# Weight slots chosen afresh in every range of a projection, with an unused option for separate output buffers

**Profile.** The page is one execution under the profiler, slowest core; times in us unless marked ns, Lnnn a source line. Parts: engine busy times, 40 slices in busy tenths (PEclk is TensorE's granted clock), DMA queues, the critical chain, the costliest instruction groups (busy, mean ns, idle before and its releaser), DMA issues. The chain is left out here.

```text
span 3282.5 us, 34715 instructions
## 1 busy us (share of the span) xinstructions
PE 3004.3 (92%) x13879; PEld 1796.3 (55%) x13879; DVE 1045.8 (32%) x2190; ACT 744.4 (23%) x1670; POOL 155.7 (5%) x256
## 2 busy tenths in 40 slices
PE   6999997999999589899999999999997685998999
PEld 3447755555454275567645666555554243464674
DVE  3441442322222120125331047333310873201242
ACT  2111551000000021234330148420001110312442
POOL 0000000011011000000000002001110001000000
PEclk9999997999999889999999999999998897999999
DMA  6665445999999811120101220012223224022200
GB/s 224 231 231 192 155 161 158 382 385 391 388 389 387 318 37 52 39 77 1 39 0 52 65 78 2 14 64 89 89 90 131 82 71 147 0 58 55 74 1 32
DMA packets 242839, 445.59 MB, mean 136 GB/s; under 512 B 26799, under 2 KB 108927, under 8 KB 239356
## 3 DMA queue, kind: packets, MB, share of 16 engines
q1 hardware_dynamic: 230678, 407.15, 35.3%
q0 software_dynamic: 9488, 22.11, 1.9%
q10 hardware_dynamic: 2518, 14.16, 1.0%
HBM read 413.20 MB, written 37.78 MB: 137 GB/s over the span
## 5 line engine op out<-in xcount | busy, mean ns | idle before, releaser
L361 PE MATMUL hyena_in_main<-hT,weight_slots 128*128 128x256 f32 (+1 forms) x1024 | 332.9, 488 | 5.0 <-PEq L1240 5.0
L361 PEld LDWEIGHTS hyena_in_main<-hT,weight_slots 128*128 128x128 f32 x1024 | 195.4, 191 | 141.7 <-issue 128.6
L2496 PE MATMUL moe_ph<-expert_weights,moe_x_T 128*64 128x256 f32 x2048 | 241.2, 389 | 15.4 <-DMA expert_weights<-w 7.4
L2496 PEld LDWEIGHTS moe_ph<-expert_weights,moe_x_T 128*64 128x64 f32 x2048 | 147.1, 140 | 124.6 <-issue 44.1
L361 PE MATMUL swa_in_main<-hT,weight_slots 128*128 128x512 f32 (+1 forms) x576 | 190.6, 491 | 5.0 <-PEq L1240 5.0
L1263 PE MATMUL post_y<-expert_weights,hT 128*128 128x512 f32 x384 | 168.1, 597 | 21.2 <-PEq L3339 20.0
L1460 PE MATMUL qkv_main<-hT,weight_slots 128*128 128x512 f32 (+1 forms) x384 | 167.8, 580 | 0.9 <-PEq L1017 0.9
L361 PE MATMUL mla_down_main<-hT,weight_slots 128*128 128x512 f32 (+1 forms) x448 | 159.3, 516 | 0.9 <-DVE expert_weights L461 0.9
L361 PEld LDWEIGHTS swa_in_main<-hT,weight_slots 128*128 128x128 f32 x576 | 110.3, 192 | 84.8 <-issue 77.7
L361 PE MATMUL mla_up_main<-expert_weights,weight_slots 128*128 128x512 f32 (+1 forms) x416 | 146.5, 511 | 2.8 <-PEq L1017 2.4
L1263 PE MATMUL post_y<-expert_weights 128*128 128x512 f32 x320 | 138.5, 593 | 1.6 <-PEq L799 1.6
(11 more groups left out here) (407 smaller groups left out, 4069.0 us busy)
## 6 DMA issues: line engine op xcount, KB each, us to landing
expert_weights<-w SPq DMA_DIRECT2D x96, 2048.0 KB, 21.4
first_w_out<-w_mod SPq DMA_DIRECT2D x12, 2048.0 KB, 8.3
expert_weights<-w_mod SPq DMA_DIRECT2D x12, 2048.0 KB
weight_slots<-w_in SPq DMA_DIRECT2D x16, 1024.0 KB
weight_slots<-c_w_in SPq DMA_DIRECT2D x16, 1024.0 KB
weight_slots<-a_w_in SPq DMA_DIRECT2D x14, 1024.0 KB
expert_weights<-scr_spectra SPq DMA_DIRECT2D x12, 1024.0 KB, 4.8
weight_slots<-b_w_in SPq DMA_DIRECT2D x10, 1024.0 KB
```

The source lines that it names most:

```text
L361: mm = pe.matmul(main[u][0:unit.rows, 0:unit.cols], lhsT, rhs, start=(c == 0), stop=(c == r.kc - 1))
L2496: mm = pe.matmul(bank[half * T:(half + 1) * T, 0:HF], x_T[:, c, :], w[:, c, half * HF:(half + 1) * HF], start=(c == 0), stop=(c == KD - 1))
```

**Old kernel.**

- median of 3 runs: 3281.64 us (3279.75 to 3284.2)
- profiled execution: time, span: 3284.2 us, 3282.5 us
- TensorE matmuls, busy: 3004.3 us, 92% of the span
- VectorE, ScalarE, GpSimd, busy: 1045.8, 744.4, 155.7 us
- HBM, mean over the span: 137 GB/s
- granted TensorE clock, mean: 0.96

**Reference program.**

```python
def mla_mixer(hx, hc, w_in, g_q, w_q, g_kv, w_kv, w_out, with_ctx_out):
    # widths: 512 (cq), 256 (ckv), 64 (kr), 1024 (gate)
    cq_x, ckv_x, kr_x, gate_x = jnp.split(hx @ w_in, split_at, axis=-1)
    q_x = queries(cq_x, True)                 # (rmsnorm(cq) @ w_q), rope
    k_x, v_x = keys_values(ckv_x, kr_x, True) # (rmsnorm(ckv) @ w_kv), rope on kr
    ...

def swa_mixer(hx, hc, w_in, sink, w_out, with_ctx_out):
    def project(h):                           # widths: 1024, 256, 256, 1024
        q, k, v, gate = jnp.split(h @ w_in, [B_WIDTH, B_WIDTH + B_KVW, B_WIDTH + 2 * B_KVW], axis=-1)
    ...
```

**Modification.**

`Range` gets a flag `apart` and a method `indices`, and `project` takes its units' numbers from that method. With the flag, the groups in slot 1 would have output buffers and semaphores of their own; every call that makes a range is as before, so the flag is False throughout and `indices` gives the numbers that `enumerate` gave. `turn` is gone: the k-th group of every range goes to slot k modulo 2, counted from the start of that range, whatever slot the range before ended in. The order of slots over a projection becomes

| projection | before | after |
|---|---|---|
| MLA down (layers 0 and 3) | 01, 0, 1, 0101 | 01, 0, 0, 0101 |
| SWA | 01010, 1, 0101 | 01010, 0, 0101 |
| MLA up, Hyena | alternating | alternating |

```diff
--- before.py
+++ after.py
@@ -167,8 +167,14 @@
 
 
 
-    def __init__(self, groups, load, units, x_T, kc):
+    def __init__(self, groups, load, units, x_T, kc, apart=False):
         self.groups, self.load, self.units, self.x_T, self.kc = groups, load, units, x_T, kc
+        self.apart = apart
+
+    def indices(self, slot):
+
+        first = len(self.units) if self.apart and slot else 0
+        return [(first + u, unit) for u, unit in enumerate(self.units)]
 
 
 def columns(w, first, kc):
@@ -251,25 +257,25 @@
 
 
 
-    n_units = max(len(r.units) for r in ranges)
+    n_units = max(len(r.units) * (2 if r.apart else 1) for r in ranges)
     aux_kinds = ("norm", "rope")
-    with_aux = {u for r in ranges for u, unit in enumerate(r.units) if unit.finish in aux_kinds}
+    with_aux = {u for r in ranges for s in range(2) for u, unit in r.indices(s) if unit.finish in aux_kinds}
     assert n_units + len(with_aux) <= 8
     loaded0 = list(Stage.loaded)
-    rounds, turn = [0, 0], 0
+    rounds = [0, 0]
     plan = []
     used, aux_used, main_used = [0] * n_units, [0] * n_units, [0] * n_units
     sent = [0] * n_units
     for r in ranges:
-        plan.append((turn, tuple(rounds), tuple(used), tuple(aux_used), tuple(main_used)))
-        rounds[turn] += (r.groups + 1) // 2
-        rounds[1 - turn] += r.groups // 2
-        turn = (turn + r.groups) % 2
-        for u, unit in enumerate(r.units):
-            used[u] += r.groups
-            sent[u] += r.groups * (not unit.kept)
-            aux_used[u] += r.groups * (unit.finish in aux_kinds + ("conv",))
-            main_used[u] += r.groups * (unit is not r.units[-1])
+        plan.append((tuple(rounds), tuple(used), tuple(aux_used), tuple(main_used)))
+        rounds[0] += (r.groups + 1) // 2
+        rounds[1] += r.groups // 2
+        for s, n in enumerate(((r.groups + 1) // 2, r.groups // 2)):
+            for u, unit in r.indices(s):
+                used[u] += n
+                sent[u] += n * (not unit.kept)
+                aux_used[u] += n * (unit.finish in aux_kinds + ("conv",))
+                main_used[u] += n * (unit is not r.units[-1])
 
     for s in range(2):
         Stage.loaded[s] += rounds[s]
@@ -306,10 +312,9 @@
         def each(eng, body):
 
 
-            for r, (turn, slot_first, *firsts) in zip(ranges, plan):
-                def one(g, half, k, r=r, turn=turn, slot_first=slot_first, firsts=firsts):
-                    s = (half + turn) % 2
-                    body(r, g, s, k + slot_first[s], *([g + f for f in first] for first in firsts))
+            for r, (slot_first, *firsts) in zip(ranges, plan):
+                def one(g, s, k, r=r, slot_first=slot_first, firsts=firsts):
+                    body(r, g, s, k + slot_first[s], *([(k if r.apart else g) + f for f in first] for first in firsts))
                 over_pairs(eng, r.groups, one)
 
         with nc.Block() as block:
```

More of the change, by code:

```diff
@@ L476, in _ @@
                 if copies:
-                    for u, _ in enumerate(ranges[0].units):
+                    for u, _ in ranges[0].indices(0):
                         pool.wait_ge(s_out[u], ranges[0].groups)
```

**Estimate beforehand.** TensorE was taken to bound the projections; six exposed weight loads (30.5 us) plus up to 16 us of slower clock gave 30 to 47 us, likeliest 45, hence 3326 us, range 3309 to 3344.

**Outcome.** New time over old: 1.0133, so slower.

| | before | after |
|---|---|---|
| median | 3280.88 us (4 runs, 3279.75 to 3284.2) | 3324.28 us (4 runs, 3322.64 to 3325.79) |
| profiled execution: time, span | 3284.2, 3282.5 us | 3324.78, 3323.1 us |

After to before the ratio is 1.0133, with a 95% interval of 1.012 to 1.0145: slower by 43 us.

What follows compares the result with a forecast made beforehand.

Steps and rivals of the forecast that it cites:

- The claim that the unused flag is neutral: Across all projections: no call sets the new flag, so the units' buffers stay as they were; only slot order acts.
- The claim that nothing hides the waits: At six loads in MLA down and SWA, TensorE has nothing else to do until the weights land.
- nothing is removed for which TensorE had waited: In the whole kernel, the change takes away nothing that TensorE waited for, so no gain offsets the loss.
- The sizes of the waits: At six handovers: two kr loads 4 us each, two MLA gates 5 each, SWA gate 5, v 7.5; sum 30.5 us.
- The clock term: Behind each of six gaps TensorE runs 5.3 us at half speed, about 2.7 us lost; six times that is 16 us.
- a gap of 4 us may escape the lower clock: Behind the shortest waits, the kr loads estimated at 4 us, TensorE may escape the loss of about 2.7 us.

**Why the prediction was right.**

**Main cause.** The weights of a projection come in groups, into two slots: TensorE works from one while the other is filled. The projection's output falls into pieces that follow each other, and after the change the first group of every piece goes to slot 0, even when the group just ahead of it is there. In MLA (twice) the pieces kr and gate, and in SWA the pieces v and gate, can then be loaded only when TensorE has finished the group before. TensorE stands for 4.13 to 6.48 us each time, 31.26 us in all, and works at half clock for 3.4 to 6.1 us behind each gap, by which about 14 us more are lost. With the old order of slots put back, and all else of the change kept, the kernel took 3280.92 us against 3281.32 us before and 3324.28 us with the change.

**The claim that the unused flag is neutral** held: the kernel with the old order put back still has the flag and the method, and stands at a ratio of 1.0 (0.999 to 1.001) to the kernel before.

**The claim that nothing hides the waits** held but for 0.9 us. TensorE set the pace there, at 4.00 us busy of 4.00 in windows of the kernel before, so the waits came through to the end: with the old order put back in MLA and the new one left in SWA alone, the kernel took 16.5 us longer than before, and its trace has SWA's two waits, 12.1 us. The prediction also said that nothing is removed for which TensorE had waited. That step missed by little: the 0.9 us for which it had waited for VectorE in MLA's projections are gone.

**The sizes of the waits** were about right, 30.5 us forecast and 31.26 us measured, in part because errors of both signs cancelled. The loads of MLA's kr, with half the bytes, were put at 4 us and took 4.13 and 4.18; the gates were put at 5 and took 5.38 to 5.58; v, whose load meets the copies of keys and mask, was put at 7.5 and took 6.48, 1.0 us less, where the other five were 0.1 to 0.6 us longer than forecast. The price of a load that nothing else hides could be read from the kernel before: the release at the end of the group, and the stretch in which the DMA queues were busy behind it. The Trainium skill's page "DMA: Bandwidth & Descriptors" (section "Rules for kernel authors") advises issuing a DMA early and waiting on its semaphore late, so that its fixed cost overlaps with compute; the trace agrees, with 31.26 us of waits where the order of slots no longer allows that.

**The clock term was somewhat too large, and one of its steps failed.** The prediction took the loss from the start of SWA, 2.7 us per gap, for all six: 16 us. In the trace of the changed kernel TensorE worked at half clock for 3.4 us behind each gap ahead of kr and for 4.0 to 6.1 us behind the other four, 28.3 us in all, which makes 1.7 to 3.0 us lost per gap and 14.1 us together. Busy time says the same: the same matmul instructions took 9.2 us more in MLA and 1.9 + 3.1 us more in SWA, 14.2 us. The step that failed is that a gap of 4 us may escape the lower clock: after gaps of 4.13 and 4.18 us the 24 first matmul instructions of kr took 10.56 us instead of 8.76. Unread products that kept TensorE busy in the six gaps brought the busy times back to those of the kernel before within 0.4 us, and the kernel from 3324.28 to 3313.96 us. So 10.3 us are shown to be the clock's by taking it away, and the trace puts 14 us down to it. The total ended near the forecast, 3324.28 for 3326 us, partly by luck: the waits were slightly over, the clock under, and 0.9 us of other waits fell away.

The Trainium skill's page "TensorE: Matmul & The Clock Gate" (section "What's actually happening") has the clock at 1.2 or 2.4 GHz by how busy the engine has been of late, and says that the number of products at the lower one differs from run to run. The trace agrees on both: 0.50 and 1.00 are the two levels here, and in a stage that the change does not touch the same 40 matmul instructions, behind waits of 1.31 and 1.32 us, took 19.88 us in the profiled execution before and 17.41 us in the one after:

```profile
2537.71 19.88 PE L3398 MATMUL conv_bank<-hT,expert_weights 128*128 128x512 f32 x40 [1.31 <-PEq L3236]
```

```profile
2567.44 17.41 PE L3403 MATMUL conv_bank<-hT,expert_weights 128*128 128x512 f32 x40 [1.32 <-PEq L3241]
```

With the old order of slots put back in the changed kernel they took 17.41 us too, so the 2.5 us are variation between executions and no effect of the change. The difference of the two spans (40.6 us) is below that of the medians (43.4 us) by about as much.

**What stays open.** From the first product of each touched projection to the first product of the projection behind it, the trace of the changed kernel is longer than before by 14.0, 17.3 and 14.0 us, 45.3 us in all. The waits, the 14.1 us at half clock and the 0.9 us of waits for VectorE that are gone make 44.5 us of it. With products in the gaps the same three stretches are longer than before by 33.8 us, so 11.5 us were won back there. By the medians it is 10.3 us, or 11.3 us when the changed kernel is taken at 3325.27 us, its median over all 20 runs on record. Why it is not the whole 14.1 us is not shown. One item is in the trace with the added products: TensorE had a granted clock of 0.57 from 1948 to 1952 us, behind SWA's projection, where no other trace has such a spell.

**What to carry to other kernels.**

With two buffers in turn, what matters is not the order within a loop but that no load goes to the buffer that is in use at that moment: a piece with an odd number of steps must hand its turn on, or the first load of the next piece is exposed in full. The price can be read beforehand from any trace of the hidden load, as the time from its release to the end of its transfers, here 4 to 6.5 us for 0.5 to 1 MB, times the number of such handovers. Add the slower clock behind the gap, here 1.7 to 3.0 us per handover in the trace, and look for handovers at every seam between loops, as the loops themselves look the same.

**What the runs showed of the hardware.**

The clock can fall after the gap is over: ahead of kr TensorE stood for 4.18 us, the granted clock was 1.00 as it resumed at 1237.69 us, and it was 0.50 from about 1238.4 to 1241.8 us with the engine busy throughout. A gap that looks short enough by the clock at its end may still cost. Behind the four longer gaps, of 5.38 to 6.48 us, the clock had fallen to 0.50 before TensorE resumed. And products that serve nothing but to keep the engine busy are worth time in a gap that cannot be avoided: they took 10.3 us off a kernel with six gaps, with the waits still there (31.4 us against 31.26 us).
